# Three products of a weight tile in the same 256 columns: a group in two PSUM banks, two groups in turn

**Profiler page.** How to read it: one execution, slowest core, us unless ns; L and a number is a source line. 1 busy time by engine, 2 the same in 40 slices (tenths; PEclk the granted TensorE clock), 3 DMA queues, 4 the chain that set the end, 5 groups by cost and what they waited for, 6 DMA issues and landing times.

```text
span 2846.1 us, 41390 instructions
## 1 busy us (share of the span) xinstructions
PE 2786.3 (98%) x16875; PEld 2304.2 (81%) x16875; DVE 1952.5 (69%) x2857; ACT 1413.5 (50%) x2168; POOL 72.8 (3%) x85
## 2 busy tenths in 40 slices
PE   6999999999999999999999999999999999999998
PEld 3777787777787777888788888888878888888887
DVE  3677465677787787786768777777566666566665
ACT  3555353533333333344667777785454444444444
POOL 0000000000000000000000001120000000000000
PEclk8999999999999999999999999999999999999999
DMA  8998857888898888885567767655565565665653
GB/s 324 364 355 270 309 207 267 302 288 317 309 334 306 317 309 305 316 296 181 203 218 228 230 208 232 218 194 178 192 221 180 191 187 187 192 190 192 182 189 118
DMA packets 379309, 697.71 MB, mean 245 GB/s; under 512 B 12225, under 2 KB 55649, under 8 KB 378353
## 3 DMA queue, kind: packets, MB, share of 16 engines
q1 hardware_dynamic: 374432, 678.47, 70.1%
q0 software_dynamic: 4080, 14.37, 1.6%
q10 hardware_dynamic: 608, 2.23, 0.2%
HBM read 686.50 MB, written 8.52 MB: 244 GB/s over the span
## 4 chain that ended last, share of the span: by engine, by line
PE 89%; DMA 4%; DVE 3%; ACT 3%; issue 0%; ACTq 0%; SPq 0%; DVEq 0%
PE bank L1561 54%; PE bank L1560 13%; PE bank L1563 13%; PE bank L1624 5%; DMA raw<-in_mlp_w 2%; DMA raw<-in_mod_w 1%; PE bank L1908 1%; ACT SQ L722 1%; DVE w_lo L1001 1%; ACT w_hi L614 1%; PE bank L1607 1%; PE bank L1641 1%; DVE acc L1022 1%; PE bank L1926 1%; DMA x_tok<-in_x_sample 0%
## 5 line engine op out<-in xcount | busy, mean ns | idle before, releaser
L1001 DVE TENSOR_TENSOR w_lo<-raw,w_hi 128x1024 fp32r<-128x1024 f32 x860 | 1022.4, 1220 | 645.7 <-ACT w_hi L614 644.5
L1561 PE MATMUL bank<-HL,w_hi 128*128 128x512 f32 x4272 | 1385.6, 399 | 16.6 <-DVE HL L1212 5.7
L614 ACT ACTIVATE w_hi<-raw 128x1024 fp32r<-128x1024 f32 x860 | 872.4, 1048 | 915.3 <-PE bank L1561 535.6
L1561 PE MATMUL bank<-HID,w_hi 128*128 128x512 f32 x2560 | 821.9, 398 | 2.0 <-DVE U L1141 1.9
L1561 PEld LDWEIGHTS bank<-HL,w_hi 128*128 128x128 f32 x4272 | 664.6, 189 | 82.8 <-issue 75.0
L1560 PE MATMUL bank<-HL,w_lo 128*128 128x256 f32 x2136 | 595.5, 279 | 0.0
L1563 PE MATMUL bank<-HL,w_lo 128*128 128x256 f32 x2136 | 593.8, 278 | 0.0
L1560 PEld LDWEIGHTS bank<-HL,w_lo 128*128 128x128 f32 x2136 | 401.7, 188 | 97.6
L1563 PEld LDWEIGHTS bank<-HL,w_lo 128*128 128x128 f32 x2136 | 402.8, 189 | 85.4
L1561 PEld LDWEIGHTS bank<-HID,w_hi 128*128 128x128 f32 x2560 | 395.3, 189 | 38.2 <-issue 36.9
L1560 PE MATMUL bank<-HID,w_lo 128*128 128x256 f32 x1280 | 356.4, 278 | 0.0
(11 more groups left out here) (240 smaller groups left out, 1462.4 us busy)
## 6 DMA issues: line engine op xcount, KB each, us to landing
raw<-in_mlp_w SPq DMA_DIRECT2D x256, 1024.0 KB, 5.5
raw<-in_mod_w SPq DMA_DIRECT2D x156, 1024.0 KB, 7.3
raw<-in_ssm_w_in SPq DMA_DIRECT2D x80, 1024.0 KB, 5.4
raw<-in_na_wqkv SPq DMA_DIRECT2D x48, 1024.0 KB, 7.4
raw_d<-in_mod_w SPq DMA_DIRECT2D x36, 1024.0 KB, 9.0
raw<-in_ssm_w_out SPq DMA_DIRECT2D x32, 1024.0 KB, 5.0
raw<-in_na_wo SPq DMA_DIRECT2D x16, 1024.0 KB, 7.3
bc_prompt<-ac_scratch SPq DMA_DIRECT2D x16, 512.0 KB, 7.8
```

The lines of the kernel that those rows point to most:

```text
L614: nc.scalar.activation(HI[place_of[k]][:, u * n:(u + 1) * n], raw[:, T % RAW_SLOTS, u * n:(u + 1) * n], ACT.Copy).then_inc(hi_ready, 1)
L1001: nc.vector.tensor_tensor(LO[place_of[k]][:, s], raw[:, T % RAW_SLOTS, s], HI[place_of[k]][:, s], ALU.subtract).then_inc(lo_ready, 1)
L1561: i = nc.tensor.matmul(bank[b][:, :], hi, a, start=first, stop=last)
```

**Timings so far.**

- time, median of 3 runs: 2850.15 us (2849.72 to 2851.02)
- profiled execution: time, span: 2847.85 us, 2846.1 us
- TensorE matmuls (PE): busy 2786.3 us, 98%, x16875
- TensorE weight loads (PEld): busy 2304.2 us, 81%, x16875
- VectorE (DVE), ScalarE (ACT): busy 1952.5 us, 69%; 1413.5 us, 50%
- L684 and L791, ACT, copy of a bank's right half to U: x384, 142.3 us; x128, 41.5 us
- L1141, DVE, sum of a bank's halves: x512, 197.5 us
- L1561, PE, `w_hi` products of 512 columns: x4272 with HL, x2560 with HID
- chain that ended last: PE 89%, DMA 4%, DVE 3%, ACT 3%

**Computes.**

```python
# per layer, for prompt (xp) and sample (xs) tokens
hp = modulate(rms_norm(xp, norm_mix[i]), mp[0], mp[1])
qp, kp, vp = qkv_heads(hp, na_wqkv[j])                    # layer 0: 2048 x 6144
op = ctx_self_attention(qp, kp, vp).reshape(bp, lp, D_MODEL) @ na_wo[j]
proj = h @ w_in                                           # layer 1: 2048 x 10368
return y @ w_out, ...                                     #          4096 x 2048
xp = xp + mp[2] * op
hp = modulate(rms_norm(xp, norm_mlp[i]), mp[3], mp[4])
xp = xp + mp[5] * (jnp.square(jax.nn.relu(hp @ mlp_w1[i])) @ mlp_w2[i])   # 2048 x 8192 x 2048
```

**Modification.** The product of `w_hi` with 512 columns becomes two of 256 columns with the same weights, and all three products of a block accumulate in the same 256 columns. A group's four sums then lie in two banks, two sums to a bank; groups take banks 0 and 1 and banks 2 and 3 in turn, and TensorE waits for the group before the last to be read. The copies to `U` and the sums of halves are dropped: VectorE reads finished sums out of PSUM for q, k, v and the residuals, and ScalarE copies a pair of sums at once to `U` for the MLP's first product and the state-space input. The semaphore `bank_free` goes, and waits that used it are put on others. Cut to its core:

```diff
+        groups = [(p, r) for p in ph if p.has_l for r in range(p.n)]
+
+        def by_scalar(gi):
+
+            p, r = groups[gi]
+            return p.kind in ("w1", "mix") and p.wid(r) == CH_N
+
+        def pair(gi, h):
+
+            return bank[2 * (gi % 2) + h][:, :]
+
+        def in_U(gi, h):
+
+            return 2 * sum(by_scalar(i) for i in range(gi)) + h + 1
+
+        def released(gi, h):
+
+            if by_scalar(gi):
+                return evac, in_U(gi, h)
+            return (dt_sum, 1) if groups[gi][0].kind == "mix" else (group_out, gi + 1)
+
...
-                    gi, width = p.G0 + rep, p.wid(rep)
-                    for b in range(width // P):
-
-                        act.wait_ge(w_read, 4 * nth[l_T(p, rep, -1)] + (b + 1 if width == CH_N else 4))
-                        if width < CH_N:
-                            nc.scalar.activation(dts[:, 1, :], bank[0][:, TOK:2 * TOK], ACT.Copy).then_inc(evac, 4)
-                            continue
-                        if gi:
-                            act.wait_ge(group_out, gi)
-                        g_sq = squares_before(p, rep)
+                    gi = p.G0 + rep
+                    if by_scalar(gi):
+                        act.wait_ge(group_out, gi)
+                        g_sq = squares_before(rep) if p.kind == "mix" else None
                         if g_sq is not None:
                             act.wait_ge(ssq_sum, g_sq + 1)
-                        nc.scalar.activation(U[:, b, :], bank[b][:, TOK:2 * TOK], ACT.Copy).then_inc(evac, 1)
-                        if norm_next(p, rep) and b:
-                            square(b - 1, p)
+                        for h in range(2):
+
+                            act.wait_ge(w_read, 4 * nth[l_T(p, rep, -1)] + 2 * h + 2)
+                            nc.scalar.activation(U[:, 2 * h:2 * h + 2, :], pair(gi, h).rearrange("p (b t) -> p b t", b=2),
+                                                 ACT.Copy).then_inc(evac, 1)
                     if norm_next(p, rep):
-                        square(3, p)
+                        for b in range(4):
+                            square(b, p)
 
...
-                gi = q_phase.G0 + rep
-                for b in range(4):
-                    act.wait_ge(w_read, 4 * nth[l_T(q_phase, rep, 0)] + b + 1)
-                    if gi:
-                        act.wait_ge(group_out, gi)
-                    nc.scalar.activation(U[:, b, :], bank[b][:, TOK:2 * TOK], ACT.Copy).then_inc(evac, 1)
...
-                    dve.wait_ge(bank_free, 4 * (gi + 2))
                     tiles = slice(4 * rep, 4 * rep + 4)
                     Uall = U[:, :, :]
 
                     def step(i, s):
                         i.then_inc(e2_step, 1)
                         dve.wait_ge(e2_step, e2_0 + steps * rep + s)
+                    if p.kind == "w1":
+                        dve.wait_ge(evac, in_U(gi, 1))
+                        step(nc.vector.scalar_tensor_tensor(Uall, Uall, 0.0, Uall, ALU.max, ALU.mult), 1)
+                        step(nc.vector.tensor_copy(HID[:, tiles, 0:TOK], Uall), 2)
+                        nc.vector.tensor_tensor(HID[:, tiles, TOK:2 * TOK], Uall, HID[:, tiles, 0:TOK],
+                                                ALU.subtract).then_inc(group_out, 1)
+                        return
+                    for h in range(2):
+                        finish_pair(rep, h)
+
+                def finish_pair(rep, h):
+
+                    gi = p.G0 + rep
+                    dve.wait_ge(w_read, 4 * nth[l_T(p, rep, -1)] + 2 * h + 2)
+                    sums = pair(gi, h).rearrange("p (b t) -> p b t", b=2)
                     if p.kind == "q":
                         g = rep % 8
-                        to = (qT if g < 4 else kT)[:, 4 * (g % 4):4 * (g % 4) + 4, :]
+                        t = 4 * (g % 4) + 2 * h
+                        to = (qT if g < 4 else kT)[:, t:t + 2, :]
                         scale = float(P) ** -0.5 if g < 4 else 1.0
                         if rep < 8:
-                            i = nc.vector.tensor_scalar(to, Uall, scale, None, ALU.mult)
+                            i = nc.vector.tensor_scalar(to, sums, scale, None, ALU.mult)
                         else:
-                            i = nc.vector.scalar_tensor_tensor(to, Uall, scale, to, ALU.mult, ALU.add)
+                            i = nc.vector.scalar_tensor_tensor(to, sums, scale, to, ALU.mult, ALU.add)
                     elif p.kind == "v":
-                        i = nc.vector.tensor_copy(vT[:, tiles, :], Uall)
-                    elif p.kind == "w1":
-
-                        step(nc.vector.scalar_tensor_tensor(Uall, Uall, 0.0, Uall, ALU.max, ALU.mult), 1)
-                        step(nc.vector.tensor_copy(HID[:, tiles, 0:TOK], Uall), 2)
-                        i = nc.vector.tensor_tensor(HID[:, tiles, TOK:2 * TOK], Uall, HID[:, tiles, 0:TOK],
-                                                    ALU.subtract)
-                    elif p.kind == "res":
+                        i = nc.vector.tensor_copy(vT[:, 4 * rep + 2 * h:4 * rep + 2 * h + 2, :], sums)
+                    else:
                         if p.name == "wout":
-                            r4 = rbc[:, :].unsqueeze(1).to_broadcast([P, 4, TOK])
-                            link(nc.vector.tensor_tensor(Uall, Uall, r4, ALU.mult))
-                        for b in range(4):
-                            i = residual(rep, b)
-                    i.then_inc(group_out, 1)
-
-                def residual(rep, b):
-
-                    layer, gate = p.more["layer"], p.more["gate"]
-                    for r in range(2):
-                        xt = X[:, 4 * rep + b, r * SEQ:(r + 1) * SEQ]
-                        gt = modv[:, layer, gate + 4 * rep + b, r:r + 1]
-                        i = nc.vector.scalar_tensor_tensor(xt, U[:, b, r * SEQ:(r + 1) * SEQ], gt, xt, ALU.mult, ALU.add)
-                    return i
-
-                def finish_block(rep, b):
-
-                    dve.wait_ge(bank_free, 4 * (p.G0 + rep + 1) + b + 1)
-                    if p.name == "wout":
-                        link(nc.vector.tensor_tensor(U[:, b, :], U[:, b, :], rbc[:, :], ALU.mult))
-                    residual(rep, b).then_inc(res_step if b < 3 else group_out, 1)
+                            r2 = rbc[:, :].unsqueeze(1).to_broadcast([P, 2, TOK])
+                            sums = U[:, 2 * h:2 * h + 2, :]
+                            link(nc.vector.tensor_tensor(sums, pair(gi, h).rearrange("p (b t) -> p b t", b=2), r2, ALU.mult))
+                        layer, gate = p.more["layer"], p.more["gate"]
+                        for b in range(2):
+                            t = 4 * rep + 2 * h + b
+                            for r in range(2):
+                                xt = X[:, t, r * SEQ:(r + 1) * SEQ]
+                                gt = modv[:, layer, gate + t, r:r + 1]
+                                i = nc.vector.scalar_tensor_tensor(xt, sums[:, b, r * SEQ:(r + 1) * SEQ], gt, xt,
+                                                                   ALU.mult, ALU.add)
+                            if norm_next(p, rep) and 2 * h + b < 3:
+                                i.then_inc(res_step, 1)
+                    if h:
+                        i.then_inc(group_out, 1)
 
...
-                    gi, width = p.G0 + rep, p.wid(rep)
-                    for b in range(width // P):
-                        dve.wait_ge(evac, 4 * gi + (b + 1 if width == CH_N else 4))
-                        if width < CH_N:
-                            nc.vector.scalar_tensor_tensor(dts[:, 0, :], bank[0][:, 0:TOK], col[:, 0:1], dts[:, 1, :],
-                                                           ALU.add, ALU.add).then_inc(bank_free, 4)
-                            continue
-                        nc.vector.tensor_tensor(U[:, b, :], bank[b][:, 0:TOK], U[:, b, :], ALU.add).then_inc(bank_free, 1)
-                        if norm_next(p, rep):
-                            finish_block(rep, b)
-                            if b == 1:
-                                for mg in rows_done(p, rep):
-                                    mod_bias(mg)
-                                scales(p)
+                    if p.wid(rep) < CH_N:
+                        dve.wait_ge(w_read, 4 * nth[l_T(p, rep, -1)] + 4)
+                        nc.vector.tensor_scalar(dts[:, 0, :], pair(p.G0 + rep, 0)[:, 0:TOK], col[:, 0:1], None,
+                                                ALU.add).then_inc(dt_sum, 1)
+                    if norm_next(p, rep):
+                        finish_pair(rep, 0)
+                        for mg in rows_done(p, rep):
+                            mod_bias(mg)
+                        scales(p)
+                        finish_pair(rep, 1)
...
+                                to = pair(p.G0 + s, b // 2)[:, TOK * (b % 2):TOK * (b % 2) + TOK]
                                 if kt % 2:
```

(38 more changed lines are left out.)

**Estimate beforehand.** The prediction took TensorE, streaming weight products, to bound the kernel: 2850 us less 5 us for waits on sums and 9 us for a shorter stream gave 2836 us, 8 times in 10 between 2796 and 2900.

**Outcome.** Change in run time: +2.3%.

The changed kernel takes 2915.89 us (median, 2915.31 to 2916.3) against 2850.59 us for the kernel before beside it: ratio 1.0232, 95% interval 1.0219 to 1.0245, 65 us slower. The forecast was 2836 us, 14 us faster, in a range from 2796 to 2900.

A forecast was written before the change was run, and what follows sets the result against it.

The forecast's parts named there:

- TensorE bounds the kernel where the change acts: Stream of weight products: TensorE busy throughout 100 us of the second layer's MLP, passing 577 matmuls, with nothing holding it up.
- The dropped copies and sums save 5 us, by TensorE's waits for them: ScalarE copies and VectorE sums lie beside the path, except TensorE's waits: 3.2 us for U, 2.7 us for dt; counted 5.
- Six products of about 0.115 us give 0.69 us, so the stream stays or shortens by 9 us: TensorE's weight products: six of 256 columns keep the 0.696 us period or shorten it by nanoseconds; 9 us taken off.
- The reading behind the step: In TensorE's old period, a 256-column product costs half a 512-column one, though next weights load beside it.
- The price without loads: TensorE's weight products: each of the six 256-column products priced at about 0.115 us, 0.69 us a period.
- The rival named against the forecast, a pitch of 0.12 us for all six: TensorE: six successive loads lack room; period 0.72 us, 24 ns more, kernel about 2930 us; chance of slower 0.30.

**Why the prediction was wrong.**

The change replaced, for each pair of k steps, two products of 512 moving columns and two of 256 by six of 256, each with its own load of 128 weight columns. It made the kernel 2.3% slower, 2850.6 to 2915.9 us. The main cause is the two additional weight loads of each pair of k steps, in a row of products too short to hide them: with the split of the 512-column product alone, and everything else left as it was, the kernel took 2920.6 us, and with 64 in place of 128 weight columns loaded for the same six products (half of the sums left out) the changed kernel took 2802.8 us.

- **TensorE bounds the kernel where the change acts: right.** It was busy throughout before and after, and 296 us less work on VectorE and ScalarE (181 and 115 us) came with 4.5 us less time.

- **The dropped copies and sums save 5 us, by TensorE's waits for them: right.** The changed kernel took 2915.6 us and the one with the split alone 2920.1 us on the same chip, 4.5 us apart; in the latter TensorE waited 4.2 us for these sums.

- **Six products of about 0.115 us give 0.69 us, so the stream stays or shortens by 9 us: wrong, and this is the step that failed.** A period took 0.72 us, 0.12 us for each product, 24 ns more than before, 83 us over 3,464 periods (the forecast counted 3,416, without the 96 products of 512 columns that read `sp_hi`). The 0.115 us was read from products of 256 columns that stood between products of 512, and there the loads cost next to nothing: the kernel before with 64 weight columns took 2847.9 us, 0.1% less than with 128. In a row of six they are not, and the same halving of the loads is worth 3.9%. The reading behind the step, that next weights were already loaded beside 256 columns in two places of the period, was true: the trace has a full load beside each of these, and the next product 0.115 us later. It did not carry over to a steady row, where each takes 0.120 us. Why two such products in turn hide their loads between products of 512 and six in turn do not stays open.

- **The price without loads was nearly right, by luck.** The 0.115 us had been read with full loads beside the products; with 64 weight columns a product of the row took 0.1136 us, so with short loads the stream would have shortened, as forecast. What was left out is that load and columns both enter the slot, the time from one product's start to the next: 0.1136, 0.1157 and 0.1196 us for 64, 96 and 128 weight columns, and 0.1117 us for 128 weight columns with 224 moving ones.

- **The rival named against the forecast, a pitch of 0.12 us for all six, was the right one.** It was priced at about 2930 us, 14 us above the measured time. From the 2934 us that 83 us of longer periods give, 4.5 us of dropped waits and about 13 us that were not charged lead to 2916; part of the 13 lies in layer 0's MLP (16 us more there, 24 us in layer 1's, of the same number of products). The split alone, at 2920.6 us, shows that the rival's size was nearly right.

- The Trainium skill, "TensorE: Matmul & The Clock Gate", section "Back-to-back issue gap", says that the spacing of a stream of loads and matmuls is set by both, pipelined. The trace agrees: 0.1196 us became 0.1136 us by a shorter load and 0.1117 us by fewer columns. The Trainium skill, "TensorE: Matmul & The Clock Gate", section "LDWEIGHTS (loading the stationary operand)", gives a load of P weight columns as P / 1.2 ns; for 128 columns that is an estimate of 107 ns. The trace agrees where the products are short: beside 192 columns full loads start 0.10 and 0.11 us apart. Products of 224 columns with full loads, 0.1117 us apart, are near it, while those of 256 columns at 0.1196 us lie above it.

- The Trainium skill, "Perfetto Trace Analysis", section "Identifying the Most-Contended Engine", says that the busy share of matmuls is not a good measure of how close TensorE is to its roofline, and names that of weight loads beside the share of peak arithmetic. On matmuls the profiles agree: busy 98% before and after, while a period grew from 0.696 to 0.72 us. The share of weight loads rose from 81% to 93%, in a kernel that needs more time for the same arithmetic; here it shows the added loads, and by itself would be misread as coming nearer to the roofline.

**What to carry to other kernels.**

Count the weight loads before splitting a long product into shorter ones with the same weights: equal columns are not equal time, and here six products in turn, each with a load of 128 columns beside 256 moving ones, cost 24 ns more in 0.7 us than the four before. A pace read from a mixed stream holds for the mix; before a row of equal products is built, look for the place where the short product already runs many times in a row, and if there is none, price it by the slower of the starts that the trace shows. When TensorE hardly waits for VectorE or ScalarE, removing some 300 us of their work buys what its waits name, here 5 us.

**What the runs showed of the hardware.**

- In a row of equal products, load and columns are not simply hidden behind each other: with 256 moving columns a product took 0.1136, 0.1157 and 0.1196 us for 64, 96 and 128 weight columns, so that even three quarters of a load still cost 2 ns over half of one.
- A full load beside 256 moving columns took 0.115 us between products of 512 columns, where halving it bought 0.1% of the time, and 0.120 us in a row of six, where halving it bought 3.9%. What makes the difference stays open.
- Starts of single matmuls are no even measure of pace: in the run with 320 and 192 columns, a product of 320 behind one of 192 started 0.08 us after it and the next product 0.17 us later, while the weight loads there started 0.11 and 0.15 us apart; the sum of a period (0.752 us) is what counts. Whether the stamp or the product is early is not shown.
- Six products of 256 columns with 64 weight columns take 0.682 us (6 x 0.1136), the mixed period of the same 1,536 columns 0.694 us (four at 100 us / 576) with the same short loads. Why the mix with 512-column products is slower per column stays open.
